# RG-LRU gates as 64x64 products on the four quarters of TensorE's array

### What does this kernel compute?

```python
def _rglru(x, h0, wa, ba, wx, bx, lam):
    B, L, _ = x.shape
    xb = x.reshape(B, L, N_BLK_A, BLK_A)          # 8 blocks of 64
    r = jax.nn.sigmoid(jnp.einsum('blnc,ncd->blnd', xb, wa).reshape(B, L, D_A) + ba)
    i = jax.nn.sigmoid(jnp.einsum('blnc,ncd->blnd', xb, wx).reshape(B, L, D_A) + bx)
    log_a = -C_RGLRU * jax.nn.softplus(-lam.astype(jnp.float32)) * r.astype(jnp.float32)
    a = jnp.exp(log_a)
    u = jnp.sqrt(jnp.maximum(-jnp.expm1(2.0 * log_a), 0.0)) * (i * x).astype(jnp.float32)
    u = u.at[:, 0].add(a[:, 0] * h0.astype(jnp.float32))
    _, h = lax.associative_scan(_lin_comb, (a, u), axis=1)
    return h, h[:, -1]

def _layer(...):
    hn = (_rmsnorm(x, pre_w) * (1.0 + scale[:, None]) + shift[:, None]).astype(x.dtype)
    z = hn @ w_in                                 # 1024 -> 3072: xa, ga, q, fr, iv, gb
    xc, conv_new = _causal_conv(xa, conv0, conv_w, conv_b)   # depthwise, width 4
    ha, h_new = _rglru(xc, h0, rg_wa, rg_ba, rg_wx, rg_bx, rg_lam)
    ya = ha * jax.nn.silu(ga.astype(jnp.float32))
    # group B: HGRN2 with 4 heads of 128, then per-head RMSNorm and its own SiLU gate -> yb
    m = jnp.concatenate([ya, yb], axis=-1).astype(x.dtype) @ w_out
    x = x + (gate[:, None] * _rmsnorm(m, post_w)).astype(x.dtype)
```

### Which lines change?

The gate weights lie compactly, 64 columns for each block, without zeros, and are loaded by two transfers instead of four; the zeroing is gone. Each block's product is 64x64 on one quarter of the array. Products whose input lies in one half of the partitions and whose output lies in the other read `xw`, a copy of half of the convolved rows moved across the halves by two VectorE copies per call of `conv`. The results of the two tiles go to two banks, with both gates of a tile in one bank; one signal stands for both gates; `turn_k` of p = 1 comes earlier. The decode's gates are treated alike. The core of the diff:

```diff
@@ -114,7 +115,8 @@
         sil = sb("sil", [P, CT, T])
-        wg = sb("wg", [P, 2, CT, P])
+        wg = sb("wg", [P, 2, 2, P])
+        xw = sb("xw", [P, 2, T])
@@ -364,12 +367,9 @@
                 sp.dma_start(stage[place[kind, c]], src[piece]).then_inc(st_ld[place[kind, c]], 16)
-                if (kind, c) == ("ada", 7):
-                    sp.wait_ge(zeroed, 1)
-                    for w, src in ((0, rg_wa), (1, rg_wx)):
-                        for odd in range(2):
-                            v = src[0].rearrange("(t two) c d -> two c t d", two=2)[odd]
-                            sp.dma_start(wg[64 * odd:64 * odd + 64, w, :, 64 * odd:64 * odd + 64], v).then_inc(wg_ld, 16)
+                if (kind, c) == ("wi", 7):
+                    for w, gate_w in ((0, rg_wa), (1, rg_wx)):
+                        sp.dma_start(wg[:, w, :, :], gate_w.rearrange("k (p n) -> k p n", p=2)).then_inc(wg_ld, 16)
@@ -501,8 +501,6 @@
                     pe.wait_ge(yb_ok.sem, yb_ok.at(n, 8))
-                    pe.wait_ge(r_sig.sem, r_sig.at(n, 4))
-                else:
                     pe.wait_ge(i_sig.sem, i_sig.at(n, 4))
@@ -549,26 +547,33 @@
+            def blocks_of(w, p, bank, lo, own, crossed):
+
+                for half in range(2):
+                    k = slice(HALF * half, HALF * half + HALF)
+                    for two in range(2):
+                        x = own(half) if two == half else crossed
+                        last = mm(bank[half][HALF * two:HALF * two + HALF, lo:lo + x.shape[1]],
+                                  wg[k, w, p, HALF * two:HALF * two + HALF], x[k, :], start=True, stop=True)
+                return last
+
             def gates(n, p):
                 pe.wait_ge(cvc.sem, cvc.at(n, 8 * p + 8))
-                for w, s in ((0, gr_ps), (1, gi_ps)):
-                    if p == 0 and w == 0:
-                        if n == 0:
-                            pe.wait_ge(wg_ld, 64)
-                        if n > 0:
-                            pe.wait_ge(ytl.sem, ytl.at(n - 1, 4))
-                        if n < BODIES - 1:
-                            pe.wait_ge(xn_ok, NT + n + 1)
-                    elif w == 1:
-                        if n == 0 and p == 0:
-                            pe.wait_ge(gate_ok, 1)
-                        pe.wait_ge(kt_sb.sem, kt_sb.at(n, p + 1))
+                pe.wait_ge(xw_ok.sem, xw_ok.at(n, 2 * p + 2))
+                if p == 0:
+                    if n == 0:
+                        pe.wait_ge(wg_ld, 32)
+                        pe.wait_ge(gate_ok, 1)
                     else:
-                        pe.wait_ge(i_sig.sem, i_sig.at(n, 2))
-                    for c in range(2):
-                        last = mm(aux[(1 + w + p) % 2][:, T * c:T * c + T], wg[:, w, 2 * p + c, :], xc[:, p, c, :],
-                                  start=True, stop=True)
-                    last.then_inc(s.sem, 1)
+                        pe.wait_ge(ytl.sem, ytl.at(n - 1, 4))
+                    if n < BODIES - 1:
+                        pe.wait_ge(xn_ok, NT + n + 1)
+                else:
+                    pe.wait_ge(i_sig.sem, i_sig.at(n, 2))
+                pe.wait_ge(kt_sb.sem, kt_sb.at(n, p + 1))
+                for w in range(2):
+                    last = blocks_of(w, p, aux, T * w, lambda c: xc[:, p, c, :], xw[:, p, :])
+                last.then_inc(g_ps.sem, 1)
@@ -736,6 +741,9 @@
                     out_rows(ring[0], 1, 0, range(KT // 2, KT)).then_inc(e_ps.sem, 1)
+                if not last_body:
+                    pe.wait_ge(i_sig.sem, i_sig.at(n, 2))
+                    turn_k(n, 1)
                 pe.wait_ge(ga_sil.sem, ga_sil.at(n, 2))
@@ -744,9 +752,7 @@
                     pe.wait_ge(dv("carried"), 2)
-                else:
-                    pe.wait_ge(r_sig.sem, r_sig.at(n, 2))
-                turn_k(n, 1)
+                    turn_k(n, 1)
                 if not first:
@@ -852,17 +858,18 @@
             pe.wait_ge(dv("gb_sb"), 1)
-            pe.wait_ge(dv("conv_d"), 16)
+            pe.wait_ge(dv("conv_d"), 18)
             for w in range(2):
-                for c in range(CT):
-                    o = TD * CT * w + TD * c
-                    last = mm(lev[1][:, o:o + TD], wg[:, w, c, :], xcd[:, TD * c:TD * c + TD], start=True, stop=True)
+                for p in range(2):
+                    last = blocks_of(w, p, (lev[1], okv[1]), TD * (2 * w + p), lambda c: xcd[:, TD * (2 * p + c):TD * (2 * p + c) + TD],
+                                     xwd[:, TD * p:TD * p + TD])
             last.then_inc(dv("gates_ps"), 1)
...
+            pe.wait_ge(dv("ri_d"), 2 * CT)
             pe.wait_ge(dv("masked"), DLEVELS + 1)
@@ -876,7 +883,6 @@
             pe.wait_ge(dv("gp_sb"), 1)
-            pe.wait_ge(dv("ri_d"), 2 * CT)
             d_states(0)
@@ -997,15 +1003,13 @@
-                act.wait_ge(gr_ps.sem, gr_ps.at(n, p + 1))
+                act.wait_ge(g_ps.sem, g_ps.at(n, p + 1))
                 act.wait_ge(iu.sem, iu.at(n, p))
                 for c in range(2):
-                    A(rr[:, c, :], aux[(1 + p) % 2][:, T * c:T * c + T], ACT.Sigmoid,
-                      bias=pcol("ba", 2 * p + c)).then_inc(r_sig.sem, 1)
-                act.wait_ge(gi_ps.sem, gi_ps.at(n, p + 1))
+                    A(rr[:, c, :], aux[c][:, 0:T], ACT.Sigmoid, bias=pcol("ba", 2 * p + c)).then_inc(r_sig.sem, 1)
                 act.wait_ge(scan.sem, scan.at(n, 2 * p))
                 for c in range(2):
-                    A(ii[:, c, :], aux[p][:, T * c:T * c + T], ACT.Sigmoid, bias=pcol("bx", 2 * p + c)).then_inc(i_sig.sem, 1)
+                    A(ii[:, c, :], aux[c][:, T:2 * T], ACT.Sigmoid, bias=pcol("bx", 2 * p + c)).then_inc(i_sig.sem, 1)
@@ -1399,6 +1403,10 @@
                             V.scalar_tensor_tensor(xc[:, p, c, :], src, w, xc[:, p, c, :], ALU.mult, ALU.add).then_inc(cvc.sem, 1)
+                for c in range(2):
+                    dve.wait_ge(cvc.sem, cvc.at(n, 8 * p + 7 + c))
+                    V.tensor_copy(xw[HALF * c:HALF * c + HALF, p, :], xc[HALF * (1 - c):HALF * (1 - c) + HALF, p, c, :])\
+                        .then_inc(xw_ok.sem, 1)
@@ -1714,6 +1722,10 @@
                 dve.wait_ge(dv("conv_d"), CT * (j + 1))
+            for c in range(2):
+                h, o = slice(HALF * c, HALF * c + HALF), slice(HALF * (1 - c), HALF * (1 - c) + HALF)
+                V.tensor_copy(xwd[h, :].rearrange("k (p t) -> k p t", p=2),
+                              xcd[o, :].rearrange("k (p c t) -> k p c t", p=2, c=2)[:, :, c, :]).then_inc(dv("conv_d"), 1)
             link(V.tensor_copy(halod.rearrange("p (c b j) -> p c b j", c=CT, b=NB), xad[:, :, :, NL:]))
@@ -1875,7 +1887,6 @@
                             base=0, channel_multiplier=1).then_inc(ident_ok, 1)
-            G.memset(wg[:, :, :, :], 0.0).then_inc(zeroed, 1)
             G.memset(khi[1][:, :], 0.0).then_inc(sets_zero, 1)
@@ -1950,6 +1961,8 @@
             a = _np.ascontiguousarray(a.reshape(KT, P, -1, 256).transpose(2, 1, 0, 3)).reshape(-1, P, KT * 256)
+        if name in ("rg_wa", "rg_wx"):
+            a = _np.ascontiguousarray(a[0].reshape(2, 2, 2, HALF, HALF).transpose(1, 3, 0, 2, 4)).reshape(P, 2 * P)
         if name == "x_prompt":
```

More of the change, by code:

```diff
@@ L41 @@
 P = 128
+HALF = P // 2
 D = 1024
@@ L184, in build @@
         u_ps = Signal("u_ps", 4)
-        gr_ps, gi_ps = Signal("gr_ps", 2), Signal("gi_ps", 2)
+        g_ps, xw_ok = Signal("g_ps", 2), Signal("xw_ok", 4)
         f_sig, k_sig, q_sb = Signal("f_sig", 2), Signal("k_sig", 2), Signal("q_sb", 2)
@@ L295, in build @@
         xcd, rrd, iid, aad = (of(xin, D + W4 * i, W4) for i in range(4))
+        xwd = of(xin, D + 4 * W4, 2 * TD)
         wilf = as_f32(wil)
@@ L777, in _ @@
             turn_mod(3, ring[1], 0)
-            pe.wait_ge(zeroed, 3)
+            pe.wait_ge(zeroed, 2)
             pe.wait_ge(carry_zero, 2)
@@ L1225, in _ @@
                 for c in range(CT):
-                    o = W4 * w + TD * c
-                    A(dst[:, TD * c:TD * c + TD], lev[1][:, o:o + TD], ACT.Sigmoid, bias=pcol(bias, c)).then_inc(dv("ri_d"), 1)
+                    o = TD * (2 * w + c // 2)
+                    A(dst[:, TD * c:TD * c + TD], (lev[1], okv[1])[c % 2][:, o:o + TD], ACT.Sigmoid, bias=pcol(bias, c)).then_inc(dv("ri_d"), 1)
             act.wait_ge(dv("ri_d"), 2 * CT)
@@ L1649, in _ @@
             rest(2)
-            dve.wait_ge(zeroed, 3)
+            dve.wait_ge(zeroed, 2)
             body(0, True, False)
```

### What does the profiler show before the change?

The page is one execution under the profiler, slowest core; times in us unless marked ns, Lnnn a source line. Parts: engine busy times, 40 slices in busy tenths (PEclk is TensorE's granted clock), DMA queues, the critical chain, the costliest instruction groups (busy, mean ns, idle before and its releaser), DMA issues.

```text
span 917.2 us, 20875 instructions
## 1 busy us (share of the span) xinstructions
PE 871.1 (95%) x8151; PEld 641.7 (70%) x8151; DVE 680.0 (74%) x1788; ACT 511.8 (56%) x1057; POOL 245.9 (27%) x332
## 2 busy tenths in 40 slices
PE   5899878999999999999999999999999999999884
PEld 4768766588756877587757976697758875686742
DVE  2587898777785878778786778588777778576866
ACT  2666686447752576347652775456744774346541
POOL 6041134213140324122331214022321314032400
PEclk9999999999999999999999999999999999999997
DMA  9995112210110111020110111010201001010324
GB/s 345 393 377 185 48 46 95 68 45 26 47 70 1 71 45 49 24 70 2 71 46 7 64 48 59 12 69 2 92 25 46 2 1 56 1 48 1 107 90 133
DMA packets 24703, 68.55 MB, mean 75 GB/s; under 512 B 3164, under 2 KB 12208, under 8 KB 20124
## 3 DMA queue, kind: packets, MB, share of 16 engines
q1 hardware_dynamic: 24604, 67.20, 20.2%
HBM read 56.24 MB, written 10.95 MB: 73 GB/s over the span
## 4 chain that ended last, share of the span: by engine, by line
PE 82%; DVE 10%; ACT 3%; DMA 3%; issue 2%; SPq 0%; DVEq 0%; ACTq 0%
PE ring L450 67%; DMA work<-in_ada_w_dram 3%; PE aux L569 3%; PE lev L524 2%; PE lev L526 2%; PE lev L525 2%; PE okv L547 1%; PE okv L549 1%; PE okv L548 1%; DVE xc L1401 1%; DVE wil L1456 1%; PE aux L509 1%; DVE wih L1687 1%; PE aux L533 1%; PE aux L585 1%
## 5 line engine op out<-in xcount | busy, mean ns | idle before, releaser
L450 PE MATMUL ring<-hnh,wih 128*128 128x256 bf16 (+1 forms) x1152 | 289.0, 262 | 2.8 <-DVE hnl L1449 2.1
L450 PE MATMUL ring<-hnl,wih 128*128 128x256 f16 (+1 forms) x1152 | 288.9, 262 | 0.0
L450 PE MATMUL ring<-hnh,wil 128*128 128x256 bf16 (+1 forms) x1152 | 288.9, 262 | 0.0
L450 PE MATMUL ring<-woh,work 128*128 128x512 f16 x512 | 162.3, 379 | 0.0
L1837 POOL TENSOR_TENSOR klo<-kk,khi 128x256 bf16<-128x256 f32 x96 | 73.8, 768 | 222.7 <-ACT khi L936 222.3
L450 PEld LDWEIGHTS ring<-hnh,wih 128*128 128x128 f16 x1152 | 109.9, 98 | 14.9 <-DVE hnl L1449 2.7
L450 PEld LDWEIGHTS ring<-hnl,wih 128*128 128x128 f16 x1152 | 109.8, 98 | 12.1 <-issue 0.2
L1304 DVE TENSOR_TENSOR qlo<-qq,qhi 128x256 f16<-128x256 f32 x112 | 66.5, 594 | 69.4 <-ACT qhi L940 60.0
L450 PEld LDWEIGHTS ring<-hnh,wil 128*128 128x128 bf16 x1152 | 109.8, 98 | 11.6
L450 PE MATMUL ring<-wih,hnh 128*128 128x512 f16 x256 | 97.1, 379 | 0.0
L450 PE MATMUL ring<-wil,hnh 128*128 128x512 bf16 x256 | 97.0, 379 | 0.0
(11 more groups left out here) (364 smaller groups left out, 1877.3 us busy)
## 6 DMA issues: line engine op xcount, KB each, us to landing
work<-in_x_prompt_dram SPq DMA_DIRECT2D x16, 512.0 KB, 3.3
out_dram<-work SPq DMA_DIRECT2D x16, 512.0 KB, 2.6
xin<-in_x_turned_dram SPq DMA_DIRECT2D x7, 1024.0 KB, 4.8
xs<-in_x_prompt_dram SPq DMA_DIRECT2D x26, 256.0 KB, 3.7
woh<-in_ada_w_dram SPq DMA_DIRECT2D x5, 1024.0 KB, 9.5
work<-in_w_in_dram SPq DMA_DIRECT2D x5, 1024.0 KB, 9.0
wol<-in_w_in_dram SPq DMA_DIRECT2D x4, 1024.0 KB, 13.2
work<-in_w_out_dram SPq DMA_DIRECT2D x4, 1024.0 KB, 4.8
```

Of the source, the lines that this page charges most:

```text
L450: last = mm(out, a(k), b(k), start=start and k == ks[0] and j == 0, stop=stop and k == ks[-1] and j == 2)
```

### How long did it take before?

| | |
|---|---|
| median of 3 runs | 921.46 us (919.75 to 921.7) |
| the profiled execution: time, span | 918.88 us, 917.2 us |
| mean granted TensorE clock | 0.987 of full |
| PE (TensorE matmul) busy | 871.1 us, 95% |
| PEld (weight load) busy | 641.7 us, 70% |
| DVE (VectorE) busy | 680.0 us, 74% |
| ACT (ScalarE) busy | 511.8 us, 56% |
| POOL (GpSimd) busy | 245.9 us, 27% |
| PE busy, 200 to 800 us | 600 of 600 us |
| gate products (L569): 128 records, median | 379 ns each |

### Did it help?

Slower: a run takes 0.96% more time than it did.

The changed kernel took 930.12 us (median of 8 runs, 925.09 to 932.17), the kernel before 921.55 us (8 runs): slower by 0.96%, ratio 1.0096 with a 95% interval of 1.0079 to 1.0113. The profiled execution has a span of 929.9 us against 917.2. TensorE's busy time fell from 871.1 to 865.4 us, and its share from 95% to 93%. In the changed kernel L556 is the gate product (L569 before), L522 the first product of a level (L524), L1344 the masked copy (L1340), L1408 the new copies and L1012 the input gate's sigmoid (L1008).

The account below looks back on a forecast made before the run. TensorE was taken to bound the kernel's middle, from 200 to 800 us. About +3 us for the sigmoid wait, less some 1.5 us given back, led to the forecast of 922.8 us, between 915.5 and 927.5.

Parts of the forecast that it names:

- +3 and -1.5 us: Whole kernel: about +3 us from the wait for the input gate's sigmoids, some 1.5 us back from transfer and decode.
- the quarters run together: Gate products on TensorE: four quarters at once should halve each 1.73 us gate set, saving 0.87 us.
- this saving may be lost: Gate sets on TensorE: the next stretch's wait for sigmoids adds about 3 us in all, whatever TensorE saves.
- the mask edge: Level 7 on TensorE waits for a VectorE mask ready at 431.81 us and starts at 432.01: 0.2 us of slack.
- The 14 us that the quarters could give on paper: Sixteen gate sets on TensorE: 0.87 us saved in each, 14 us over all, if nothing else were in the way.
- The delay: VectorE in front of the state levels: four added copies of 0.27 us each, 1.1 us per stretch.
- the sum per body: Each stretch of 256 positions: 1.1 us of copies less 0.7 us of slack before the next stretch, +0.4 us.
- the second edge: Next stretch on TensorE waits for the input gate's sigmoids, 0.69 us of slack: +0.4 us per stretch, about +3 us.
- The give-back: The earlier, smaller gate-weight transfer and the shorter decode products: some 1.5 us saved.

### Why was the prediction wrong?

The forecast was 922.8 us with a range of 915.5 to 927.5; measured were 930.1. Slower was the likeliest direction given, but the forecast had +1.3 us and 8.6 us were measured. (Its terms, +3 and -1.5 us on 921.46, give 923.0 and not 922.8.)

**The main cause is the delay of the copies in front of a mask.** The new VectorE copies stand ahead of level 7, whose products on TensorE wait for a masked copy on VectorE that empties their bank. TensorE, which had no idle time there, waits 1.91 us in each body, and a body takes 101.73 us instead of 100.70. In bodies 1 to 6 that is 6.1 of the 8.6 us. With the copies left out and the quarter products kept (those whose input had been copied then read the wrong rows, at the same shapes), a body took 100.20 us and the kernel 915.2 us; with the same copies moved behind that mask, 101.0 us and 923.4 us.

**That the quarters run together held.** A gate set of eight recorded passes over the whole array, the second of a body, took 1.73 us, and one of sixteen on quarters 1.02 us. The forecast said half, 0.87. More is lost at the seams. Around the first set, before and after:

```profile
418.35 0.19 PE L524 MATMUL lev<-qhi,khi 128*128 128x64 bf16 x1
...
418.70 1.97 PE L569 MATMUL aux<-xc,wg 128*128 128x256 f32 x8
420.51 0.27 PE L450 MATMUL ring<-hnh,wih 128*128 128x256 bf16 x1
```

```profile
423.72 0.19 PE L522 MATMUL lev<-qhi,khi 128*128 128x64 bf16 x1
...
424.16 0.43 PE L556 MATMUL aux<-xc,wg 64*64 64x256 f32 x1
...
425.19 0.28 PE L450 MATMUL ring<-hnh,wih 128*128 128x256 bf16 x1
```

The first set itself went from 1.81 to 1.03 us, and the level in front of it from 0.35 to 0.44 us: 0.69 us saved. At the second set the product in front went from 0.21 to 0.31 us and the float32 products behind, up to the next 512-column product, from 1.33 to 1.44 us: 0.50 us saved. The forecast had 0.87 for each. The Trainium skill, "TensorEngine Tiling (Array Packing)", section "Key Properties", says that a change of tiling mode drains TensorE; the 0.09 to 0.11 us at these three seams agree with it.

**That this saving may be lost held.** The first set stands ahead of the mask edge. With both sets at full size again the wait for the mask was 1.2 us instead of 1.9: TensorE merely arrives later. Even with no copies 0.4 us of wait stays. The 14 us that the quarters could give on paper were 5.4 us in the kernel without copies, the best one measured.

**The delay was mis-sized.** The forecast put it at 1.1 us per body, four copies of 0.27 us. VectorE before and after, from the first convolution of each pair to the next operand work:

```profile
411.89 0.73 DVE L1399 TENSOR_SCALAR xc<-xa,par 128x256 f32<-128x256 f32 x2
412.65 3.12 DVE L1401 SCALAR_TENSOR_TENSOR xc<-xa,par,xc 128x256 f32<-128x256 f32 x6
415.69 0.42 DVE L1304 TENSOR_TENSOR qlo<-qq,qhi 128x256 f16<-128x256 f32 x1
...
426.56 0.73 DVE L1399 TENSOR_SCALAR xc<-xa,par 128x256 f32<-128x256 f32 x2
...
431.05 0.42 DVE L1304 TENSOR_TENSOR qlo<-qq,qhi 128x256 f16<-128x256 f32 x1
```

```profile
417.26 0.73 DVE L1403 TENSOR_SCALAR xc<-xa,par 128x256 f32<-128x256 f32 x2
418.02 3.12 DVE L1405 SCALAR_TENSOR_TENSOR xc<-xa,par,xc 128x256 f32<-128x256 f32 x6
421.17 0.61 DVE L1408 COPY xw<-xc 64x256 f32<-64x256 f32 x2
421.81 0.42 DVE L1308 TENSOR_TENSOR qlo<-qq,qhi 128x256 f16<-128x256 f32 x1
...
432.69 0.73 DVE L1403 TENSOR_SCALAR xc<-xa,par 128x256 f32<-128x256 f32 x2
```

The first stretch went from 415.69 - 411.89 = 3.80 us to 421.81 - 417.26 = 4.55 us, the second from 4.49 to 5.26 us (437.95 - 432.69). That is 1.52 us per body. A copy takes 0.29 us and a pair 0.61 us; the rest is lost overlap. Before, the operand work started 0.08 us ahead of the end of the convolution in front of it; now the copies start 0.03 us after that end, and the operand work 0.03 us after theirs. The Trainium skill, "VectorE: DVE Perf Modes", section "Two Vector instructions with no wait between them", says that a VectorE instruction whose operands start in another group of 32 partitions than those of the one before starts only when all earlier ones have finished. The copies go from one half of the partitions to the other, and the trace agrees with it.

**The step that failed is the sum per body.** The forecast named both tight edges, the mask in front of level 7 with 0.2 us of slack and the input gate's sigmoids in front of the next body with 0.69 us, and took the second as the one that sets the time: 1.1 - 0.7 = 0.4 us per body. By its own sizes that choice followed: the mask edge delays level 7 by 1.1 - 0.2 = 0.9 us, and the second set behind it would have given 0.87 us back. Both sizes failed. Measured from the body's first convolution, the mask comes 1.53 us later and level 7 starts 1.39 us later; from level 7 to the next body TensorE takes 12.47 us instead of 12.96, so only 0.49 us comes back. The next body so starts 0.90 us later, and 0.13 us more is lost behind: +1.03 us per body. The mask edge binds, and the second edge nearly does: the sigmoids end 1.41 us later, 0.72 us beyond their slack and 0.18 us before the next body starts. So with the right delay the second edge alone would also have given about 0.7 us and not 0.4. With the copies moved behind the mask the second edge did bind, with 0.5 us of wait, and a body took 101.0 us, 0.3 us more than before; since the copies stand elsewhere there, this does not confirm the forecast's 0.4.

**The give-back was not seen.** The forecast allowed 1.5 us for the smaller weight transfer and the shorter decode products, without a row for it. Body 0's first convolution starts at 106.80 us, before at 106.63; in the four other kernels with the smaller transfer it starts between 104.81 and 106.72, so this start varies by 2 us between executions and shows no gain. The stretch behind the last body's convolution, with the decode in it, took 103.0 us before and 104.0 and 106.2 us in two executions of the same new code.

**The first body was left out of the sum.** It took 107.0 us instead of 103.9. With full products in that body alone it took 104.6 us, and the kernel 926.0 us, 6.1 us over the kernel before instead of 8.6. In the window from 125 to 145 us the granted clock was 0.74 of full with quarter products there and 0.91 with full ones.

What stays open: the two profiled executions lie 12.7 us apart and the medians 8.6 us. Bodies 1 to 6 are settled: they took 609.9 us in the changed kernel and 609.8 us in the kernel with full products in the first body alone, against 603.8 before. The rest lies in body 0 and behind the last body, where the time varies from execution to execution, so their shares of the 8.6 us are not known to better than some 2 us.

### What carries over to other kernels?

An engine that is busy without a gap can still have a partner that is only 0.2 us ahead of it. Before work moves from the busy engine to the partner, list every edge between them with its slack and add up each edge with the measured costs: the saving counts only where it lies behind the edge that binds, and the added work only where it lies ahead of it. If a copy has to be added, it goes where its engine waits, not in front of what the other engine waits for; here that took back about half of the copies' cost, 0.7 of 1.5 us per body.

### What did the hardware show that was not expected?

- Quarter products cost time at their seams with full-array work, 0.09 to 0.11 us at three of the four seams of a body, and a set of them ran at 1.02 us where half of the full set is 0.87.
- In the first body, where TensorE waits several times for VectorE, quarter products went with a clock that stayed longer at its lower level of 1.2 GHz. From that body's first convolution to the next body's the mean granted clock was 0.97 of full in the three kernels with full products there, and 0.90, 0.94 and 0.94 in the three with quarter products; the body took 103.9, 104.6 and 104.6 us against 107.0, 107.4 and 108.0. The added time does not lie at one place. The projection of 24 products behind the first gate set took 4.32 us in the changed kernel, but 3.60 and 3.18 us in the other two kernels with quarters, and 2.62, 3.19 and 3.36 us behind full products. In the later bodies, where the granted clock is full, it took 2.62 us in the kernel before and 2.63 us in the changed one. Each of these kernels was profiled once; why the quarters have this effect was not tried.
